# Eight experts' second slots: 16 rows in place of 32, gathered and turned once for all experts

## The chip, the cores and the metric

The program runs on one core of a Trainium2 chip. A core has a matrix engine (TensorE, PE, with its weight loads shown as PEld), three elementwise engines (VectorE or DVE, ScalarE or ACT, GpSimd or POOL), a queue engine that issues most transfers (SyncE, SP), and 16 DMA engines between HBM and on-chip memory. The metric is the device time of one execution in microseconds (us), median of the runs.

## What is computed

A two-layer streaming encoder on 512 tokens of width 1024, all in float32. Each layer adds a mixer of two attention branches and a feed-forward part. Layer 0 has a dense feed-forward, layer 1 a mixture of 8 experts, of which every token takes its two best:

```python
def swiglu(h, w_gate, w_up, w_down):
    return (jax.nn.silu(h @ w_gate) * (h @ w_up)) @ w_down

def moe_swiglu(h, w_router, w_gate, w_up, w_down):
    logits = (h @ w_router).astype(jnp.float32)
    top_v, top_i = lax.top_k(logits, TOP_K)
    top_w = jax.nn.softmax(top_v, axis=-1)
    ...
    for e in range(N_EXPERTS):
        out = out + combine[..., e:e + 1] * swiglu(h, w_gate[e], w_up[e], w_down[e])
```

An expert's gate and up matrices are 1024 x 1408, its down matrix 1408 x 1024. With the reference's own inputs the router sends 131, 132, 113, 119, 120, 126, 142 and 141 tokens to experts 0 to 7 (1024 choices in all).

## The kernel before

Every float32 product is made of rounded parts: x = hi + lo, w = hi + lo, and the result is hi·hi + hi·lo + lo·hi. ACT makes the hi part of a weight tile (`expert_hi`, L1016), DVE the lo part (`expert_lo`, L1375), PE multiplies.

The experts run one after the other, a *section* each. A section goes through 36 weight units of up to 512 KB: units 0 to 23 are gate and up, in three chunks of 4, 4 and 3 blocks of 128 features (4 gate units, then 4 up units for each chunk); units 24 to 35 are down. Twelve raw buffers and six split buffers run ahead of PE: SP loads unit u+12 when the lo part of unit u is done, ACT and DVE split unit u+6 when PE is done with unit u.

Tokens of an expert come in two *slots*: slot 0 has P = 128 rows, slot 1 has TAIL = 32 rows, so one section takes CAP = 160 tokens. Each engine reads the expert's count and takes one of two bodies:

- Up to 128 tokens, *one-slot* (`slots == 1`): the tokens are the stationary operand, and the weights stream past in 512 or 384 columns (`token_products`, L2359 to L2361).
- Over 128, *two-slot*: the weights are stationary and the tokens stream (`feature_products`). The gathered rows lie turned in `xt` in the order slot-1 hi, slot-0 hi, slot-0 lo, slot-1 lo, so that one matmul of 2·CAP = 320 columns (L2384) takes hi and lo past the hi weights, and a second one of CAP = 160 columns (L2386) takes hi past the lo weights. ACT and DVE then add the hi and lo halves (`low_columns`, L1261 and L1262, sums at L1842 and L1848). The down products take 512 columns in either body, three matmuls for slot 0 (L2359 to L2361) and two for slot 1 (L2357, L2358).

A two-slot section has 8 k-steps x 11 blocks x 2 = 176 pairs of such matmuls. If any expert has more than CAP tokens (`most > CAP`), 24 further sections run, for eight experts in three more rounds.

Rows get to an expert so: the router's lists stand in `lists`, a column for each expert and slot; unused rows point to a row of zeros. POOL gathers the rows of section p+2 with an indirect DMA for each slot (L900; two rows only for slot 1 where the expert has up to 128). PE turns them in the down part of section p+1, slot 0 after unit 28 and slot 1 after unit 31 (`TURN_X`, `turn_rows`, eight transposes each, L2345); ACT and DVE take the hi and lo parts from PSUM into `xt` (`turned_x`, L1252 and L1379). In the first section both slots are turned ahead of unit 0. At the end of a section POOL scatters its rows to DRAM (L929), and the last section mixes and normalizes them.

What sets the order: each engine runs its own program in order, with waits on semaphores (`xt_turned`, `xt_lo_ready`, `y_copied`, `tail_summed`, `tail_up` and others). Around the first section it is: DVE makes the lists (L1790), SP has sent the rows to DRAM and now waits for the first gather before it goes on with weights, POOL gathers, PE turns.

## Time and profile before

| | us |
|---|---|
| median of 3 runs | 1550.81 |
| lowest and highest run | 1550.41, 1554.85 |
| span of the profiled execution, first to last instruction | 1550.1 |
| first matmul of an expert's section, from the span's start | 1051.06 |

The profile is a page of totals and a trace of one execution. Its busy times count how long instructions are in flight; matmuls are pipelined, so what a matmul costs PE is read from the distance between the *starts* of neighbours, not from its own duration. "Idle before" names the engine whose event ended a wait. The sections of experts 0, 1, 6 and 7 are two-slot here, those of 2 to 5 one-slot.

### The profile page before, as it was taken

The page shows a single profiled execution, that of the slowest core. Times are in us where ns is not written, and L with a number is a line of the kernel's source. Part 1 is how long each engine was busy: PE and PEld are TensorE (multiplying, and loading weights), DVE is VectorE, ACT ScalarE, POOL GpSimd, SP SyncE. Part 2 cuts the span into 40 slices and gives each one's busy share as a digit, 9 for nine tenths or more (in the row PEclk, how much of TensorE's full clock was granted, in tenths as well). Part 3 has the DMA queues.
Part 4 walks back from the last instruction along what each step waited for, and adds up shares of the span by engine and source line. Part 5 has one row for each costly group of instructions (what it writes and reads, how often), then busy time and mean ns, then how long its engine had stood idle before and what let it go on. Part 6 is the DMA issues. An engine that isn't in the chain of part 4 may idle for free.

```text
span 1550.1 us, 24600 instructions
## 1 busy us (share of the span) xinstructions
PE 1529.5 (99%) x8392; PEld 1321.4 (85%) x8393; DVE 1099.5 (71%) x1784; ACT 872.2 (56%) x1418; POOL 333.7 (22%) x350
## 2 busy tenths in 40 slices
PE   8999999999999999999999999999999999999997
PEld 6888888888999988887888888879898888889895
DVE  7657765758989963436657766776676998887587
ACT  5436665335445442224347764565576888886564
POOL 0204564003544600002015662010000011110000
PEclk9999999999999999999999999999999999999999
DMA  6732212242453233336322112519777999997773
GB/s 221 205 99 69 64 66 82 83 149 84 161 182 131 89 123 91 98 105 153 108 78 80 59 63 88 190 65 327 254 254 256 364 383 373 391 376 267 239 257 132
DMA packets 89793, 265.79 MB, mean 171 GB/s; under 512 B 12497, under 2 KB 22737, under 8 KB 89680
## 3 DMA queue, kind: packets, MB, share of 16 engines
q1 hardware_dynamic: 82864, 248.59, 47.0%
q0 software_dynamic: 6816, 15.74, 3.5%
q8 instruction: 65, 1.06, 0.3%
q14 instruction: 48, 0.39, 0.1%
HBM read 242.84 MB, written 19.83 MB: 169 GB/s over the span
## 4 chain that ended last, share of the span: by engine, by line
PE 93%; DVE 3%; ACT 1%; DMA 1%; issue 1%; SPq 0%; DVEq 0%; ACTq 0%; POOLq 0%
PE ps L1978 14%; PE ps L1983 14%; PE ps L1979 14%; PE ps L2384 8%; PE ps L2359 5%; PE ps L2361 5%; PE ps L2360 5%; PE ps L2386 3%; PE ps L2264 2%; PE ps L2265 2%; PE ps L2272 2%; PE ps L2145 2%; PE ps L2233 2%; PE ps L2234 2%; PE ps L2238 2%; PE ps L2178 1%
## 5 line engine op out<-in xcount | busy, mean ns | idle before, releaser
L973 ACT ACTIVATE w_hi<-raw 128x1024 fp32r<-128x1024 f32 (+1 forms) x124 | 129.3, 1043 | 214.2 <-PE ps L1983 211.1
L1978 PE MATMUL ps<-h_hi,w_hi 128*128 128x512 f32 x544 | 219.9, 404 | 1.0 <-DVE h_lo L1395 0.6
L1979 PE MATMUL ps<-h_lo,w_hi 128*128 128x512 f32 x544 | 212.9, 391 | 0.0
L1983 PE MATMUL ps<-h_hi,w_lo 128*128 128x512 f32 x544 | 212.7, 391 | 0.0
L1375 DVE TENSOR_TENSOR m_lo<-m_raw,m_hi 128x1024 fp32r<-128x1024 f32 x144 | 167.9, 1191 | 58.8 <-ACT m_hi L1016 50.9
L1370 DVE TENSOR_TENSOR w_lo<-raw,w_hi 128x1024 fp32r<-128x1024 f32 (+1 forms) x94 | 112.9, 1201 | 101.6 <-ACT w_hi L973 96.7
L1016 ACT ACTIVATE m_hi<-m_raw 128x1024 fp32r<-128x1024 f32 x144 | 145.3, 1031 | 54.2 <-PE ps L2358 25.9
L2384 PE MATMUL ps<-xt,m_hi 128*128 128x320 f32 x592 | 154.3, 347 | 0.3 <-issue 0.3
L2386 PE MATMUL ps<-xt,m_lo 128*128 128x160 f32 x592 | 140.3, 237 | 0.0
L1983 PEld LDWEIGHTS ps<-h_hi,w_lo 128*128 128x128 f32 x544 | 102.1, 188 | 22.4
L1375 DVE TENSOR_TENSOR m_lo<-h_rows,m_hi 128x1024 fp32r<-128x1024 f32 (+1 forms) x96 | 102.0, 1087 | 22.1 <-ACT m_hi L1016 21.7
L1978 PEld LDWEIGHTS ps<-h_hi,w_hi 128*128 128x128 f32 x544 | 102.6, 189 | 14.4 <-DVE h_lo L1395 1.0
L1979 PEld LDWEIGHTS ps<-h_lo,w_hi 128*128 128x128 f32 x544 | 102.9, 189 | 12.7 <-issue 0.7
L2386 PEld LDWEIGHTS ps<-xt,m_lo 128*128 128x128 f32 x592 | 113.1, 191 | 0.1
L1016 ACT ACTIVATE m_hi<-h_rows 128x1024 fp32r<-128x1024 f32 (+1 forms) x96 | 90.1, 951 | 40.8 <-PE ps L2358 19.7
L2384 PEld LDWEIGHTS ps<-xt,m_hi 128*128 128x128 f32 x592 | 111.1, 188 | 0.9 <-issue 0.8
L900 POOL DMA_INDIRECT xg<-h_dram,lists x18 | 23.9, 1328 | 350.8 <-PE ps L2345 280.7
L728 POOL TENSOR_TENSOR w_lo<-raw,w_hi 128x512 fp32r<-128x512 f32 x64 | 82.7, 1293 | 55.6 <-DVE probs L1509 54.8
L1089 ACT ACTIVATE pT_hi<-ps 128x256 fp32r<-128x256 f32 (+3 forms) x128 | 50.7, 396 | 40.2 <-PE ps L2145 37.2
L1978 PE MATMUL ps<-a_both,w_hi 128*128 128x512 f32 x176 | 68.5, 389 | 0.0
L1979 PE MATMUL ps<-a_both,w_hi 128*128 128x512 f32 x176 | 68.5, 389 | 0.0
L1983 PE MATMUL ps<-a_both,w_lo 128*128 128x512 f32 x176 | 68.5, 389 | 0.0
(371 smaller groups left out, 4066.9 us busy)
## 6 DMA issues: line engine op xcount, KB each, us to landing
m_raw<-moe_g SPq DMA_DIRECT2D x88, 512.0 KB, 5.4
raw<-w_in SPq DMA_DIRECT2D x68, 512.0 KB, 3.3
m_raw<-moe_down SPq DMA_DIRECT2D x56, 512.0 KB, 5.7
raw<-w_gu SPq DMA_DIRECT2D x44, 512.0 KB, 3.9
h_rows<-moe_g SPq DMA_DIRECT2D x32, 512.0 KB, 5.1
h_rows<-moe_g SPq DMA_DIRECT2D x32, 384.0 KB, 4.7
h_rows<-moe_down SPq DMA_DIRECT2D x24, 512.0 KB, 5.6
m_raw<-moe_g SPq DMA_DIRECT2D x24, 384.0 KB, 5.4
```

The lines of the kernel that those rows point to most:

```text
L728: ins = pool.tensor_tensor(lo, raw[:, n % RAW, c0:c1], hi.bitcast(F32), ALU.subtract)
L973: A.activation(split_of(n, 0, cols)[0], raw[:, n % RAW, 0:cols], ACT.Copy).then_inc(hi_ready, 1)
L1016: A.activation(hi_of(u)[:, 0:cols], raw_of(u)[:, 0:cols], ACT.Copy).then_inc(m_hi_ready, 1)
L1370: V.tensor_tensor(lo, raw[:, n % RAW, 0:cols], hi.bitcast(F32), ALU.subtract).then_inc(lo_ready, 1)
L1375: V.tensor_tensor(lo_part(u)[:, 0:cols], raw_of(u)[:, 0:cols], hi_of(u)[:, 0:cols].bitcast(F32), ALU.subtract).then_inc(m_lo_ready, 1)
L1978: E.matmul(ps[:, bank, :], wh, hi, start=first, stop=False)
L1979: E.matmul(ps[:, bank, :], wh, lo, start=False, stop=False)
L1983: return E.matmul(ps[:, bank, :], wl, hi, start=False, stop=final)
L2359: E.matmul(out, hi[:, x, :], wh, start=start, stop=False)
L2360: E.matmul(out, hi[:, x, :], wl, start=False, stop=False)
L2384: E.matmul(ps[:, bank + b, 0:2 * CAP], hi_of(u)[:, at:at + P], xt[:, k, P - TAIL:3 * P + TAIL], start=k == 0, stop=False)
L2386: mm = E.matmul(ps[:, bank + b, 0:CAP], lo_part(u)[:, at:at + P], xt[:, k, P - TAIL:2 * P], start=False, stop=k == KD - 1)
```

## The change

`TAIL` becomes 16, so CAP is 144, and the two gate and up matmuls have 288 and 144 columns. All sizes that follow from CAP or TAIL shrink with it.

The slot-1 rows of all eight experts are 8 x 16 = 128 rows, as many as one turn takes. SP copies the eight lists of 16 into one column `tail_list` (eight small transfers), POOL gathers all 128 rows at once, PE turns them after unit 1 of the first section (`turn_tails`), ACT and DVE split them into `tail_hi` and `tail_lo`. The per-section gather, turn and split of slot 1 go, but for the first section's, which stay as they were with 16 rows, and those of the further rounds. In their place POOL copies 16 columns of `tail_hi` and of `tail_lo` to `xt` (`put_tails`), after PE has turned slot 0 of the next section; a two-slot section waits for that (`tail_put`).

`tail_rows` lie in slot 1 of `y_stage`, `tail_hi` in the place of `entry_hit`, which nothing uses any more by then; `tail_lo` takes the place of a pad.

```diff
-TAIL = 32
+TAIL = 16
...
+        tail_hi = entry_hit[:].rearrange("p j c i -> p (j c i)").rearrange("p (k c) -> p k c", c=EXPERTS * TAIL)
+        tail_rows = y_stage[:, 1, :]
...
# SP
+            sp.wait_ge(lists_ready, 1)
+            for e in range(EXPERTS):
+                sp.dma_start(tail_list[e * TAIL:(e + 1) * TAIL, :], lists[0:TAIL, SLOTS * e + 1, 0:1]).then_inc(tail_listed, 16)
             for sl in range(SLOTS):
                 sp.wait_ge(xg_in[sl], 16)
...
# POOL
-                for sl in range(SLOTS):
+                for sl in range(SLOTS if p == 0 or p >= N_SEC else 1):
...
+            def put_tails(p):
+                mine = slice(p * TAIL, (p + 1) * TAIL)
+                if p == 1:
+                    pool.wait_ge(tail_lo_ready, TAILS_TURNED)
+                pool.tensor_copy(xt[:, :, x_part(0, 1)], tail_hi[:, :, mine])
+                pool.tensor_copy(xt[:, :, x_part(1, 1)], tail_lo[:, :, mine]).then_inc(tail_put, 1)
+                pool.wait_ge(tail_put, p)
...
+                pool.wait_ge(xg_in[0], 16 * (p + 2))
+                pool.wait_ge(xt_turned, 2 * (p + 2))
+                if p + 1 < N_SEC:
+                    put_tails(p + 1)
...
             gather(0)
+            pool.wait_ge(tail_listed, 16 * EXPERTS)
+            pool.indirect_dma_start(out=tail_rows, out_offset=None, in_=h_dram,
+                                    in_offset=bass.IndirectOffsetOnAxis(ap=tail_list[:, 0:1], axis=0)).then_inc(tails_in, 16)
...
# ACT, ahead of the first section (DVE the same for tail_lo)
             turned_x(0, 1, FIRST_TURN_BANKS)
+            for hb in range(2):
+                A.wait_ge(tail_turned, 2 + hb + 1)
+                A.activation(tail_hi[:, 4 * hb:4 * hb + 4, :], ps[:, TAIL_BANK + hb, :].rearrange("p (k c) -> p k c", c=P),
+                             ACT.Copy).then_inc(tail_hi_ready, 1)
...
-                    if u in TURN_X and not last:
-                        turned_x(i * 4 + 4 * (first + 1), TURN_X.index(u))
+                    if u == TURN_X[0] and not last:
+                        turned_x(i * 2 + 2 * (first + 1), 0)
+                    if u == TURN_X[1] and first == N_SEC:
+                        turned_x(i * 2 + (TAILS_TURNED + 2), 1)
...
# PE
+            def turn_tails():
+                E.wait_ge(tails_in, 16)
+                for k in range(KD):
+                    tr = E.transpose(ps[:, TAIL_BANK + k // 4, (k % 4) * P:(k % 4 + 1) * P], tail_rows[:, k * P:(k + 1) * P], ident[:])
...
+                    elif slots > 1:
+                        E.wait_ge(tail_put, i + first)
...
                             E.wait_ge(y_copied, i * SLOTS + (SLOTS * first + SLOTS))
+                            if opening:
+                                E.wait_ge(tail_lo_ready, TAILS_TURNED)
...
+                        if opening and slots > 1 and u == 1:
+                            turn_tails()
...
-                        if u in TURN_X and turn_next:
+                        if turn_next and u in (TURN_X if first == N_SEC else TURN_X[:1]):
```

How the rows of two engines move. First PE in the opening of the two-slot first section, before: turn of slot 0, idle matmuls, turn of slot 1, and then the pairs of unit 0.

```order
L2345 MATMUL ps<-ident,xg 128x128 x8
L1988 MATMUL ps<-idle 128x512 x3
L2345 MATMUL ps<-ident,xg 128x128 x8
L1988 MATMUL ps<-idle 128x512 x2
L2384 MATMUL ps<-xt,m_hi 128x320
L2386 MATMUL ps<-xt,m_lo 128x160
```

Now, at the end of unit 1 (the opening itself keeps its order; `y_stage` is where the tail rows lie):

```order
L2438 MATMUL ps<-xt,m_hi 128x288
L2440 MATMUL ps<-xt,m_lo 128x144
L2399 MATMUL ps<-ident,y_stage 128x128 x8
L2438 MATMUL ps<-xt,m_hi 128x288
L2440 MATMUL ps<-xt,m_lo 128x144
```

The eight transposes of all tails come in behind unit 1, and every pair is narrower.

PE behind unit 31 of a two-slot section, before:

```order
L2357 MATMUL ps<-m_hi,at_both 128x512
L2358 MATMUL ps<-m_lo,at_both 128x512
L2345 MATMUL ps<-ident,xg 128x128 x8
L2359 MATMUL ps<-m_hi,at_hi 128x512
L2360 MATMUL ps<-m_lo,at_hi 128x512
```

Now:

```order
L2411 MATMUL ps<-m_hi,at_both 128x512
L2412 MATMUL ps<-m_lo,at_both 128x512
L2413 MATMUL ps<-m_hi,at_hi 128x512
L2414 MATMUL ps<-m_lo,at_hi 128x512
L2415 MATMUL ps<-m_hi,at_lo 128x512
```

The slot-1 turn is gone here, in each of the seven sections that prepare a next one.

POOL around the first gathers, before (the two gathers of section 0, then those of section 1 with the branch on the count):

```order
L900 DMA xg<-h_dram,lists 128x1024
L900 DMA xg<-h_dram,lists 32x1024
L900 DMA xg<-h_dram,lists 128x1024
L890 TENSOR_LOAD counts
L890 ISA x2
L890 COMPARE_AND_BRANCH
L900 DMA xg<-h_dram,lists 32x1024
```

Now (the copies come from `tail_hi`, which lies in `entry_hit`, and `tail_lo`):

```order
L913 DMA xg<-h_dram,lists 128x1024
L913 DMA xg<-h_dram,lists 16x1024
L961 DMA y_stage<-h_dram,tail_list 128x1024
L913 DMA xg<-h_dram,lists 128x1024
L930 COPY xt<-entry_hit 128x8x16
L931 COPY xt<-tail_lo 128x8x16
L913 DMA xg<-h_dram,lists 128x1024
```

The tails' gather stands between those of section 0 and section 1, and two copies ahead of each later gather.

## Rows read from the trace of the kernel before

**Rows 1.** The page: busy time by engine.

```profile
PE 1529.5 (99%) x8392; PEld 1321.4 (85%) x8393; DVE 1099.5 (71%) x1784; ACT 872.2 (56%) x1418; POOL 333.7 (22%) x350
```

**Rows 2.** Stretches (sections 0 and 3): length, PE, PEld, DVE, ACT, POOL; clock, DMA, GB/s.

```profile
1051.00:1123.00 72.00, 71.94 (x477) 67.55 (x478) 48.38 (x60) 42.51 (x61) 4.29 (x4) 1.00 0.87 300
...
1244.00:1293.00 49.00, 49.00 (x242) 42.13 (x241) 44.10 (x48) 41.11 (x51) 6.05 (x5) 1.00 1.00 385
```

**Rows 3.** Groups of PE, 1040 to 1551: count, busy us, mean ns, idle before.

```profile
L2384 PE MATMUL ps<-xt,m_hi 128*128 128x320 f32 x592 | 154.3, 347 | 0.3 <-issue 0.3
...
L2384 PE MATMUL ps<-xt,m_hi_last 128*128 128x320 f32 x112 | 30.3, 347 | 0.0
...
L2345 PE MATMUL ps<-ident,xg 128*128 128x128 f32 x128 | 16.6, 273 | 1.1 <-DMA xg<-h_dram,lists 1.1
```

**Rows 4.** Timeline in section 0, pairs and weight loads: start us, us, engine, line.

```profile
1051.28 0.19 PEld L2384 LDWEIGHTS ps<-xt,m_hi 128*128 128x128 f32 x1
1051.35 0.35 PE L2384 MATMUL ps<-xt,m_hi 128*128 128x320 f32 x1
1051.39 0.19 PEld L2386 LDWEIGHTS ps<-xt,m_lo 128*128 128x128 f32 x1
...
1051.54 0.19 PEld L2384 LDWEIGHTS ps<-xt,m_hi 128*128 128x128 f32 x1
...
1061.42 0.35 PE L2384 MATMUL ps<-xt,m_hi_last 128*128 128x320 f32 x1
```

**Rows 5.** Timeline of PE, runs of equal matmuls: 512, then 384 columns.

```profile
1100.71 0.39 PE L2361 MATMUL ps<-m_hi,at_lo 128*128 128x512 f32 x1
...
1102.98 0.39 PE L2361 MATMUL ps<-m_hi,at_lo 128*128 128x512 f32 x1
...
1222.96 0.34 PE L2361 MATMUL ps<-m_hi,xt 128*128 128x384 f32 x1
...
1226.96 0.33 PE L2360 MATMUL ps<-m_lo_last,xt 128*128 128x384 f32 x1
```

**Rows 6.** Timeline of PE around the slot-1 turn of section 0.

```profile
1114.55 0.40 PE L2358 MATMUL ps<-m_lo,at_both 128*128 128x512 f32 x1
1114.79 1.04 PE L2345 MATMUL ps<-ident,xg 128*128 128x128 f32 x8
...
1115.89 0.39 PE L2360 MATMUL ps<-m_lo,at_hi 128*128 128x512 f32 x1
```

**Rows 7.** Timelines: the lists and the first gathers; the program's first small transfer.

```profile
1040.70 0.16 DVE L1790 TENSOR_SCALAR lists<-ps 128x16 uint32<-128x16 f32 x1
...
1043.09 1.05 POOL L900 DMA_INDIRECT xg<-h_dram,lists  x1 [6.58 <-DMA h_dram<-h_rows]
...
1047.70 1.09 PE L2345 MATMUL ps<-ident,xg 128*128 128x128 f32 x8 [1.10 <-DMA xg<-h_dram,lists]
...
0.82 0.39 SPq L579 DMA_DIRECT2D gains<-g_mix  x1
```

**Rows 8.** Transfers issued in 0 to 60: count, KB each, us to landing.

```profile
k_lo<-k_lo POOLq DMA_DIRECT2D x8, 128.0 KB, 7.9
...
gains<-g_mix SPq DMA_DIRECT2D x1, 8.0 KB, 1.8
```

**Rows 9.** Timeline of ACT and DVE in the opening, up to unit 6's split.

```profile
1048.39 1.09 ACT L1252 ACTIVATE xt<-ps 128x512 fp32r<-128x512 f32 x2 [3.97 <-PE ps L2345]
...
1051.76 1.28 ACT L1269 ACT_TABLE_LOAD   x1 [1.13 <-issue]
...
1055.19 1.23 DVE L1375 TENSOR_TENSOR m_lo<-m_raw,m_hi 128x1024 fp32r<-128x1024 f32 x1 [2.64 <-ACT m_hi L1016]
```

**Rows 10.** A copy of POOL in the attention part: count, busy us, mean ns.

```profile
L766 POOL CAST q_both<-y_sum 64x512 fp32r<-64x512 f32 x30 | 18.3, 609 | 22.6 <-DVE stat L1498 9.4 <-POOL w_lo L728 3.9 <-DVE probs L1509 3.6
```

**Rows 11.** Timeline at unit 25 of section 0: DVE's up sums, PE's first slot-1 product.

```profile
1098.12 0.65 DVE L1848 TENSOR_TENSOR m_act<-ps,m_other 128x480 f32<-128x480 f32 x1
...
1099.35 0.39 PE L2357 MATMUL ps<-m_hi,at_both 128*128 128x512 f32 x1
```

More of the change, by code:

```diff
@@ L197, in build_kernel @@
         most = sb("most", [P, 1], I32, routed)
+        tail_list = sb("tail_list", [EXPERTS * TAIL, 1], U32, routed)
         routed.close()
@@ L213, in build_kernel @@
         at_lo = sb("at_lo", [P, KFE, P], F32R, expert)
-        sb("expert_pad", [P, D - P], F32, expert)
+        tail_lo = sb("tail_lo", [P, KD, EXPERTS * TAIL], F32R, expert)
         y_stage = sb("y_stage", [P, SLOTS, D], F32, expert)
@@ L289, in build_kernel @@
         xt_turned, xt_hi_ready, xt_lo_ready = sem("xt_turned"), sem("xt_hi_ready"), sem("xt_lo_ready")
+        tail_turned, tail_hi_ready, tail_lo_ready = sem("tail_turned"), sem("tail_hi_ready"), sem("tail_lo_ready")
+        tail_listed, tails_in, tail_put = sem("tail_listed"), sem("tails_in"), sem("tail_put")
         m_silu_ready, m_act_ready = sem("m_silu_ready"), sem("m_act_ready")
@@ L300, in build_kernel @@
         last_rows_ready, last_hi, last_lo, placed, kept = (sem(n) for n in ("last_rows_ready", "last_hi", "last_lo", "placed", "kept"))
-        y_back = [sem(f"y_back{m}") for m in range(2 * TT)]
-        mixed, mix_step, sq_ready, root_ready, inv_ready, scaled, act_out, dve_out = sem("mixed"), sem("mix_step"), sem("sq_ready"), sem("root_ready"), sem("inv_ready"), sem("scaled"), sem("act_out"), sem("dve_out")
+        y_back, X_TILE = x_in, 16
+        mixed, sq_ready, root_ready, inv_ready, scaled, act_out, dve_out = sem("mixed"), sem("sq_ready"), sem("root_ready"), sem("inv_ready"), sem("scaled"), sem("act_out"), sem("dve_out")
         N_SMALL = 5
@@ L368, in build_kernel, with later_tails @@
         ALONE = 3
-        TURN_BANKS, FIRST_TURN_BANKS = (0, 2), (0, 4)
+        TURN_BANKS, FIRST_TURN_BANKS, TAIL_BANK = (0, 2), (0, 4), 6
+        assert EXPERTS * TAIL == P
+        TAILS_TURNED = 4
+        def later_tails(q):
+            return q - N_SEC + 2
         T_MOVES = 2 * len(CHUNKS) + 1
@@ L910, in sent_by @@
                 return 16 * (p if p <= LAST else p - 1)
-            def next_rows(p, second_round):
-                for sl in range(SLOTS):
-                    pool.wait_ge(xg_in[sl], 16 * (p + 2))
-                pool.wait_ge(xt_turned, 4 * (p + 2))
+            def put_tails(p):
[5 more added lines that the diff above has]
+                pool.wait_ge(tail_put, p)
+            def next_rows(p, second_round):
+                pool.wait_ge(xg_in[0], 16 * (p + 2))
+                pool.wait_ge(xt_turned, 2 * (p + 2))
+                if p + 1 < N_SEC:
+                    put_tails(p + 1)
+                else:
+                    pool.wait_ge(xg_in[1], 16 * later_tails(p + 1))
+                    pool.wait_ge(tail_turned, TAILS_TURNED + 2 * (p + 2 - N_SEC))
                 gather(min(p + 2, N_SEC + MORE_SEC - 1), second_round=second_round)
@@ L944, in _ @@
             pool.sem_inc(stage_free, SLOTS)
-            for sl in range(SLOTS):
-                pool.wait_ge(xg_in[sl], 16 * (N_SEC + 1))
+            pool.wait_ge(xg_in[0], 16 * (N_SEC + 1))
+            pool.wait_ge(xg_in[1], 16 * later_tails(N_SEC))
+            pool.wait_ge(tails_in, 16)
             pool.wait_ge(rows_in, 16)
@@ L1348, in _ @@
                     section(0, LAST, SLOTS, last=True)
[L1349 to L1350 removed]
+                turned_x(2 * N_SEC, 0)
+                turned_x(TAILS_TURNED, 1)
                 for u in range(M_SPL):
@@ L1825, in _ @@
             hit_ins.then_inc(last_rows_ready, 1)
+            for hb in range(2):
+                V.wait_ge(tail_hi_ready, 2 + hb + 1)
+                mine = slice(4 * hb, 4 * hb + 4)
+                lo_of(tail_lo[:, mine, :], ps[:, TAIL_BANK + hb, :].rearrange("p (k c) -> p k c", c=P),
+                      tail_hi[:, mine, :]).then_inc(tail_lo_ready, 1)
             def mix(t, c, base):
-                V.wait_ge(y_back[2 * t + c], 16 * (base + 1))
+                V.wait_ge(y_back[2 * t + c], X_TILE + 16 * (base + 1))
                 if c:
@@ L1871, in section @@
                             lo_of(lo, full, hi).then_inc(at_lo_ready, SLOTS // slots)
-                    if u in TURN_X and not last:
-                        turned_x(i * 4 + 4 * (first + 1), TURN_X.index(u))
+                    if u == TURN_X[0] and not last:
+                        turned_x(i * 2 + 2 * (first + 1), 0)
+                    if u == TURN_X[1] and first == N_SEC:
+                        turned_x(i * 2 + (TAILS_TURNED + 2), 1)
                 if last:
@@ L1945, in _ @@
                 V.sem_inc(y_copied, SLOTS)
-                turned_x(4 * N_SEC, 0)
-                turned_x(4 * N_SEC, 1)
+                turned_x(2 * N_SEC, 0)
+                turned_x(TAILS_TURNED, 1)
                 for u in range(M_SPL):
@@ L2410, in one_pass @@
                         continue
-                    if u == 1 and slots == 1:
-                        E.wait_ge(xt_lo_ready, i * 4 + (4 * first + 4))
                     E.wait_ge(m_lo_ready, i * M_UNITS + (first * M_UNITS + u + 1))
@@ L2452, in one_pass @@
                                 E.wait_ge(at_lo_ready, i * 6 + (6 * first + SLOTS + 2 * len(CHUNKS)))
-                            turn_rows(TURN_X.index(u), i * 16 + 16 * (first + 2))
+                            turn_rows(TURN_X.index(u), i * 16 + 16 * (first + 2 if u == TURN_X[0] else later_tails(first + 1)))
             E.br_cond(E.value_load(counts[0:1, 0:1], min_val=0, max_val=T) > P, on_true="first_two", on_false="first_one")
@@ L2497, in _ @@
                 E.wait_ge(kept, TT)
-                for sl in range(SLOTS):
-                    turn_rows(sl, 16 * (N_SEC + 1))
+                turn_rows(0, 16 * (N_SEC + 1))
+                turn_rows(1, 16 * later_tails(N_SEC))
                 with E.Fori(0, MORE_SEC) as i:
```

33 lines of the change are left out of this document (20 added, 13 removed).

## The prediction, made before the changed kernel ran

> **What bounds the kernel now.** I read the page first: PE is busy 99% of the span, no other engine over 71% [rows 1]. So a gain has to shorten PE's own work, and a loss has to make PE wait. Next the busy time by stretch, for the experts' sections alone: in a two-slot section PE is busy 71.94 of 72.00 us, in a one-slot section 49.00 of 49.00, at a granted clock of 1.00, the upper of the two levels (2.4 GHz) [rows 2]. Then the groups of PE: the idle time before the gate and up matmuls is 0.3 us over all sections, before the turns 1.1 us, the wait for the very first gather [rows 3]. The reader is to see that every PE interval taken out of a section comes off the end, until some other engine is late. Last the timeline, because busy time misleads here: the 320-column matmul shows 0.35 us in flight, but the next 320-column one starts 0.26 us later, with a 160-column one in between [rows 4]. I count starts only.
>
> **The narrower pairs.** There are 592 + 112 = 704 pairs [rows 3], four two-slot sections of 176. From the second pair (1051.35) to the 41st (1061.42) 39 pairs take 10.07 us, 0.2582 us each [rows 4]. What part of that hangs on columns? Runs of equal matmuls give the price of a column: ten steps of 512 columns take 2.27 us, 0.2270 each, and 23 steps of 384 take 4.00 us, 0.1739 each [rows 5]; that is 0.0531 us for 128 columns, 0.415 ns a column. By this line a 320-column step is 0.1739 - 64 x 0.000415 = 0.1473 us, and a 160-column step would be 0.081. They add up to 0.228, not to 0.258. The weight loads tell where the rest is: they start alternately 0.11 us apart (1051.28 to 1051.39) and 0.15 us apart (1051.39 to 1051.54) [rows 4], and 128-column transposes, each with a load of its own, also step at 0.11 us ((1.04 - 0.27) / 7) [rows 6]. So 0.15 is the 320-column step and 0.11 is a load that the 160-column matmul is too short to cover: 0.1473 + 0.111 = 0.258, the pair as measured.
>
> Hence 288 columns save 32 x 0.415 = 13.3 ns of a pair, and 144 instead of 160 save nothing, as the load behind them already sets that step. The pair becomes 0.2449 us; 704 x 0.0133 = 9.4 us. The bounds: 0 if the pair is held by something else altogether, and 48 x 0.415 = 19.9 ns, 14.0 us, if all 48 columns count. I take 9.4, as it alone reproduces 0.258 from rows.
>
> The Trainium skill has two rules here, on the page TensorE: Matmul & The Clock Gate. Its section on LDWEIGHTS gives a load as its columns over 1.2, an estimate of 107 ns for 128, whatever streams past; the trace agrees (0.11 us), and this rule speaks against half of the narrowing. Its section Back-to-back issue gap gives columns / 2.4 + 2.5 ns for a warm matmul alone; by that a pair would be 205 ns, which the trace contradicts (258), and the saving 20 ns a pair, the first rival below.
>
> **The turns.** Around the slot-1 turn of section 0, from the last matmul ahead of it (1114.55) to the second one behind (1115.89), pass 1.34 us [rows 6]; two 512-column steps would be 0.454, so a turn costs PE 0.886 us. There are 16 turns now (128 transposes) [rows 3]. Seven slot-1 turns go, the one of all tails comes: 6 x 0.886 = 5.3 us. Bounds: 4.6 to 5.9, should the new turn between narrow pairs cost nothing extra or twice as much. ACT's and DVE's two narrow evictions go with each turn; neither bounds a section, so that is worth nothing.
>
> **The new waits in the opening, and why I price them at zero.** Behind DVE's lists (done at 1040.86) SP issues eight small transfers; one takes 0.39 us to issue [rows 7] and 1.8 us to land [rows 8]: 1040.9 + 8 x 0.39 + 1.8 = 1045.8. Behind them on SP stand the weight loads of units 7 to 11, which waited for the first gather (1047.70) anyway. POOL then gathers the tails. The first gather, also of 128 rows, took from 1043.09 to 1047.70, 4.6 us, until PE moved [rows 7]; with busy queues a transfer of POOL took 7.9 us [rows 8]. So the tails land between 1050.4 and 1053.7. PE asks for them after units 0 and 1, 16 pairs, at 1051.06 + 16 x 0.245 = 1054.98: 1.3 to 4.6 us to spare. I take no stall; the first gather is the nearer row. Landing later costs one for one.
>
> ACT stands at the tails' turn, in front of its whole first section. The turn ends near 1055.9, two evictions of 128x512 took 1.09 us, loop entry 1.13, and from table load to the finished lo part of unit 6 it took 1051.76 to 1056.42, 4.66 us [rows 9]: 1062.8. PE needs unit 6 at 1051.06 + 0.89 + 6 x 8 x 0.245 = 1063.7, so 0.9 us remain, and the units behind come every 1.96 us while ACT and DVE need about 1.2. DVE's `tail_lo` is done by about 1058, and PE asks for it at unit 4, 1059.8. Price zero, at worst 1 us.
>
> **POOL's copies.** No row shows POOL copying 8 x 16 elements; a cast of 512 per partition took 0.61 us [rows 10], so two copies lie between 0 and 1.2 us. They start when PE has turned slot 0 after unit 28; at least 36 matmuls of 0.227 us, 8.2 us, follow before the next section asks for `tail_put`. POOL is busy 4.29 of 72 us [rows 2]. What queues behind the copies is the gather for the section after, a section early. Price zero at both ends.
>
> **One tight place.** In unit 25 PE's first slot-1 product needs DVE's up sums. They ended at 1098.77, and PE came at 1099.35: 0.58 us [rows 11]. If ACT and DVE pace that chunk alone, PE now comes 8 units x 6 pairs x 0.0133 = 0.64 us earlier, a stall of 0.06 us in each of four sections; the sums also shrink from 480 to 432 columns. Zero to 0.3 us in all; I take zero.
>
> **Sum.** 9.4 + 5.3 = 14.7 us off a span of 1550.1: 1535.4. The median of the runs lies 0.7 us over that span (1550.8), so 1536.1 us, 0.95% faster.
>
> **The rivals.**
> - *Every column counts.* PE's pair shrinks in proportion to its streamed columns plus a fixed overhead: 14.0 + 5.3 = 19.3, 1531.5 us. For it: a fixed 58 ns a pair also gives 0.258. Against it: the 0.11 us between loads, the same as for transposes. The page named above has the rule (issue gap) that would give this.
> - *The pair doesn't move.* Something that rows 4 don't separate holds 0.258; only the turns gain: 1545.5 us. Against it: 384 and 512 columns do differ as streams should [rows 5].
> - *Weights late in the one-slot sections.* The DMA engines are busy 1.00 there at 385 GB/s [rows 2]. If that is their limit, the four sections give back the turn: 4 x 0.886 = 3.5, 1539.6 us. Against it: PE shows no wait at that share, and the slot-1 gathers' bytes go.
> - *Tails late.* The gather lands after 1054.98. Five us late: 1541.1 us. 94 of its 128 rows are the same row of zeros, which no row here prices.
> - *Overflow, the slower side.* From 145 tokens for one expert on, `most > CAP` runs 24 further sections of 72 - 176 x 0.0133 - 0.89 = 69 us each (the stretch of section 0 [rows 2] less the two gains), some 1,650 us: about 3,190 us. Against it: the reference's largest expert has 142, so two tokens would have to be routed otherwise and all to one expert.
>
> **How the numbers follow.** A measurement of this kernel tells apart about 0.3%, 4.7 us: faster is below 1546.2. Chances: forecast 0.76, every column 0.07, no change of the pair 0.05, weights late 0.04, tails late 0.05, overflow 0.01, a loss that I don't see 0.02. Forecast's own range is 1534 to 1538, from the bounds of the turns, the opening and the tight place. The range for all is 1531 to 1541: it takes in the first and third rival and tails late by up to 5 us, and leaves out about 0.1. Faster is everything but overflow, the unseen loss and half of the unmoved pair, whose time lies at the bound: 0.94. Same is that half and some of the unseen loss: 0.04; slower the rest: 0.02.
>
> **What would show it.** Right: the distance from 288-column start to 288-column start is 0.245 us, weight loads alternate 0.11 and 0.134 apart, 80 transposes of gathered rows in place of 128, none after unit 31, the turn of all tails near 1055 without a wait ahead of it, a two-slot section near 69 us and a one-slot one near 47.4. Wrong: a pair at 0.238 or 0.258; a wait of PE for the tails' DMA, or for `tail_put` at a section's start; ACT waiting on PE in the opening for so long that unit 6 comes late; DVE's up sums as the releaser of PE in unit 25.

## The result: 1542.2 us, a gain of 9.5 us where 14.7 were forecast

| | median | runs | ratio to before (95%) |
|---|---|---|---|
| before | 1551.67 us | 1550.41 to 1554.85 (4) | |
| changed | 1542.16 us | 1541.60 to 1544.22 (4) | 0.994 (0.9927 to 0.9953) |

The sign was right, the size was not: the time lies 1.2 us above the top of the range and 6.1 above the forecast. The profiled execution has a span of 1539.9 us, 10.2 under the one of before, where the forecast had 1535.4.

The page of the changed kernel, against [rows 1]:

```profile
PE 1517.9 (99%) x8344; PEld 1309.4 (85%) x8345; DVE 1093.9 (71%) x1772; ACT 867.9 (56%) x1406; POOL 331.6 (22%) x358
```

The groups of PE from 1040 us on (count, busy us, mean ns, idle before), against [rows 3]:

```profile
L2438 PE MATMUL ps<-xt,m_hi 128*128 128x288 f32 x592 | 147.6, 342 | 1.1 <-DVE m_lo L1414 0.8 <-DVE xt L1418 0.3
...
L2392 PE MATMUL ps<-ident,xg 128*128 128x128 f32 x72 | 9.4, 273 | 1.2 <-DMA xg<-h_dram,lists 1.2
...
L2399 PE MATMUL ps<-ident,y_stage 128*128 128x128 f32 x8 | 1.1, 280 | 1.2 <-DMA y_stage<-h_dram,tail_list 1.2
```

PE still sets the time, and the work went where it should: 80 transposes of gathered rows in place of 128. But two idle times are new, and they stand in the right-hand column: 1.2 us ahead of the tails' turn, and 0.8 us ahead of a pair, released by DVE's `m_lo`. Each is at one place.

**The first place, the opening.** The timeline of SP's queue (start us, us, engine, line; idle time before in brackets):

```profile
1042.69 5.04 SPq L648 DMA_DIRECT2D tail_list<-lists  x8
1050.35 0.33 SPq L583 DMA_DIRECT2D h_rows<-moe_g  x1
```

POOL's timeline, the gather of the tails:

```profile
1050.37 0.94 POOL L961 DMA_INDIRECT y_stage<-h_dram,tail_list  x1 [2.18 <-DMA tail_list<-lists]
```

And PE's, the last pair of unit 1 and the tails' turn:

```profile
1056.81 0.23 PE L2440 MATMUL ps<-xt,m_lo 128*128 128x144 f32 x1
1058.19 1.09 PE L2399 MATMUL ps<-ident,y_stage 128*128 128x128 f32 x8 [1.16 <-DMA y_stage<-h_dram,tail_list]
```

The eight small transfers keep SP's queue for 5.04 us, 0.63 each. POOL waits for them until 1050.37, and in that moment SP starts the weight loads. The transfers of this stretch (count, KB, us from issue to landing):

```profile
y_stage<-h_dram,tail_list POOLq DMA_INDIRECT x1, 7.8
```

PE has done units 0 and 1 at 1057.0 and stands until 1058.19.

**The second place, the way into the last section.** DVE's timeline, from its last operation of section 6:

```profile
1457.19 1.21 DVE L1934 TENSOR_TENSOR y_stage<-ps,m_other 16x1024 f32<-16x1024 f32 x1 [0.35 <-ACT m_other L1357]
1464.43 1.22 DVE L1414 TENSOR_TENSOR m_lo<-m_raw,m_hi 128x1024 fp32r<-128x1024 f32 x1 [6.03 <-ACT m_hi L1048]
```

PE's, the first pair of unit 6:

```profile
1465.71 0.40 PE L2438 MATMUL ps<-xt,m_hi 128*128 128x288 f32 x1 [0.80 <-DVE m_lo L1414]
```

DVE is 6.03 us without an operation of its own. The releaser that the view names, ACT's `m_hi`, had been ready since 1461.9; in this gap DVE leaves the loop, loads `most` and `counts` and branches, and from the first branch (1458.21) to the next instruction (1463.58) pass 5.37 us. Before, the same way took 4.38 us. The timeline of before, PE's first pair of the last section and that sum of DVE:

```profile
1461.42 0.31 PE L2384 MATMUL ps<-xt,m_hi 128*128 128x320 f32 x1
...
1465.65 1.21 DVE L1887 TENSOR_TENSOR y_stage<-ps,m_other 32x1024 f32<-32x1024 f32 x1 [0.36 <-ACT m_other L1318]
```

PE's first pair of the last section in the changed kernel:

```profile
1452.96 0.29 PE L2438 MATMUL ps<-xt,m_hi 128*128 128x288 f32 x1
```

DVE's sum stands 4.23 us behind that pair in both traces, so the slot-1 turn that is gone moved both engines alike. Two things differ: the branch took 1.0 us longer here, and the 48 pairs of units 0 to 5, behind which PE asks for unit 6, take 48 x 11.8 ns = 0.6 us less.

**A third place that the change doesn't touch.** The stretch from 10 to 16 us (length; PE, PEld, DVE, ACT, POOL; clock, DMA share, GB/s):

```profile
10.00:16.00 6.00, 5.07 (x14) 3.72 (x15) 5.61 (x8) 5.31 (x9) 0.00 (x0) 0.72 0.98 282
```

The granted clock is 1.00 there in the first trace of before. Here it is at the lower level for 3.4 us behind a wait of PE for its first weights, and PE is 1.8 us behind from then on, 0.2 by the wait and 1.6 by the clock.

So the account from 1535.4 to 1539.9, by the starts of PE's matmuls: 1.3 for the tails, 1.0 for the last section, 1.8 at the start, and 1.1 since the pairs saved 8.3 us in place of 9.4 (below); together 5.2, which is 0.7 more than there is to explain. As much is won back behind the last pair, from which it is 42.8 us to the end of the span in place of 43.5; the second trace of before (`e0_before`) has 42.8 there too, so that is no gain of the change. From the span to the time it is 1.7 us in this execution (1541.6) and 1.7 to 1.9 in all others, where my sum has 0.7; that is 1.0 more, and 0.6 is the lead of the median over the profiled execution.

### The profile page after: what moved, and what is told of

It is laid out like the page before. It is cut to its first block, busy times and chain, and to the rows that moved or that the text cites. A ratio compares the mean times of both kernels' runs of the same rounds, so it can differ in the third digit from the quotient of the medians.

```text
span 1539.9 us, 24431 instructions
## 1 busy us (share of the span) xinstructions
PE 1517.9 (99%) x8344; PEld 1309.4 (85%) x8345; DVE 1093.9 (71%) x1772; ACT 867.9 (56%) x1406; POOL 331.6 (22%) x358
## 3 DMA queue, kind: packets, MB, share of 16 engines
q8 instruction: 65, 1.06, 0.3%
## 4 chain that ended last, share of the span: by engine, by line
PE 92%; DVE 3%; issue 1%; ACT 1%; DMA 1%; SPq 0%; DVEq 0%; ACTq 0%
PE ps L2025 14%; PE ps L2026 14%; PE ps L2030 14%; PE ps L2438 7%; PE ps L2413 5%; PE ps L2415 5%; PE ps L2414 5%; PE ps L2440 3%; PE ps L2311 2%; PE ps L2312 2%; PE ps L2319 2%; PE ps L2192 2%; PE ps L2280 2%; PE ps L2281 2%; PE ps L2285 2%
## 5 line engine op out<-in xcount | busy, mean ns | idle before, releaser
L2438 PE MATMUL ps<-xt,m_hi 128*128 128x288 f32 x592 | 147.6, 342 | 1.1 <-DVE m_lo L1414 0.8
L2440 PE MATMUL ps<-xt,m_lo 128*128 128x144 f32 x592 | 136.1, 230 | 0.0
L930 POOL CAST xt<-entry_hit 128x128 fp32r<-128x128 f32 x7 | 4.9, 705 | 283.5 <-PE ps L2392 283.5
```

Of the source, the lines that this page charges most:

```text
L2438: E.matmul(ps[:, bank + b, 0:2 * CAP], hi_of(u)[:, at:at + P], xt[:, k, P - TAIL:3 * P + TAIL], start=k == 0, stop=False)
L2440: mm = E.matmul(ps[:, bank + b, 0:CAP], lo_part(u)[:, at:at + P], xt[:, k, P - TAIL:2 * P], start=False, stop=k == KD - 1)
```

## Experiments

Two theories. **Mine:** the forecast holds where it counts intervals of PE; what is missing are the two waits and what follows them. **The rival:** the pairs or the turns never paid, because the new copies, the packing or the memory behind them cost PE something spread over all sections. Ratios are to the kernel before, run beside it on the same chip.

### The kernel before against itself

> The kernel before, once more. In its first trace the granted clock was 1.00 from 0 to 30 us; in the changed kernel's trace it stood at 0.72 between 10 and 16 us (at 0.50 for 3.4 us of it) and the starts of the matmuls fell 1.65 us behind there, in code that the change doesn't touch. Theory: whether the clock falls there hangs on when the first weights land, in any kernel, so this run too can show 0.50 near 12 us and is then 1.7 us longer than its first trace (span near 1551.8). Rival: the fall belongs to the changed kernel; then every run of the kernel before shows 1.00 there and a mean granted clock of 0.998, against 0.995 to 0.997 of the four runs of the changed kernel.

1549.47 us, ratio 0.9991 (0.9981 to 1.0), span 1548.5; its granted clock does not fall at 12 us. Two sets of runs of one kernel can be 0.1% apart, which is the measure for all that follows. A low clock at the start is not the changed kernel's: the second profile of the changed kernel, `a1_again`, shows it at 12 us too, and so does `e3_second144`, which is the kernel before but for one width; in `e5_swap`, with the opening of the changed kernel, it is missing. It is a thing of single executions, some 1.6 us where it happens. What decides it is not shown: `e2_first288` has as long a wait of PE at this place as `e3_second144` (1.1 us) and no low clock behind it.

### Narrow slots alone

```diff
-TAIL = 32
+TAIL = 16
-        sb("expert_pad", [P, D - P], F32, expert)
+        sb("expert_pad", [P, D + P], F32, expert)
```

> The kernel before with second slots of 16 rows and nothing else (each section still gathers and turns its own second slot). Theory: the pairs step 0.2465 us on average as in the changed kernel, 704 x 0.0117 = 8.2 us less; PE then stands some 0.5 to 1 us at unit 6 of the last section, since DVE's way into that section is not shorter; so 7.2 to 7.7 us faster than before, ratio near 0.995. Rival: if the wait at the last section comes from the gathers or copies of the changed kernel, it is not here and the gain is the full 8.2; if the pairs were slowed by POOL's copies, the pair is 0.245 here and the gain 9.4.

1542.03 us, ratio 0.9943 (0.9929 to 0.9956). Laid beside the kernel before start by start, PE gains in the two-slot sections alone, 8.2 us. The pair is 246.4 ns as in the changed kernel, so POOL's copies don't slow it. The expected wait at the last section is not there, but for another reason than the rival's: DVE's branch took 3.70 us in this execution. The heavy result is the time: **the narrowing alone is as fast as the whole change.** Packing the tails gains nothing net in the changed kernel's median.

### The last section's entry

The two bodies in the other order; the lines that stand for the further rounds are left out:

```diff
-            with V.If(crowded > CAP):
+            with V.If(crowded <= CAP):
+                with V.If(V.value_load(counts[0:1, LAST:N_SEC], min_val=0, max_val=T) <= P):
+                    section(0, LAST, 1, last=True)
...
+            with V.Else():
...
-            with V.Else():
-                with V.If(V.value_load(counts[0:1, LAST:N_SEC], min_val=0, max_val=T) <= P):
-                    section(0, LAST, 1, last=True)
...
```

> The changed kernel with the two bodies behind DVE's question whether a further round is needed in the other order in the code, so that the path that runs follows the loop directly instead of lying behind the long body of the other path. Same work. Theory: DVE's 5.3 us between the branch (1458.21) and its next instruction (1463.58) are the fetch of far code; behind the loop it is under 2 us, the lo part of unit 6 of the last section is done before 1463, PE doesn't wait there, and the time is 0.9 us less. Rival: the time is a price of any branch out of a loop; then DVE's gap stays at 4.4 to 5.3 us and PE's wait of 0.8 us with it.

1542.21 us, ratio 0.9941 (0.9927 to 0.9954). DVE's timeline at the same place:

```profile
1458.37 1.21 DVE L1934 TENSOR_TENSOR y_stage<-ps,m_other 16x1024 f32<-16x1024 f32 x1 [0.35 <-ACT m_other L1357]
1461.94 1.22 DVE L1414 TENSOR_TENSOR m_lo<-m_raw,m_hi 128x1024 fp32r<-128x1024 f32 x1 [2.36 <-ACT m_hi L1048]
```

Its idle time falls from 6.03 to 2.36 us (the branch itself from 5.37 to 0.08; what is left ends when ACT's `m_hi` is ready), and PE waits at unit 6 no longer. The far jump was the cost: the branch takes 0.08 us in all five traces with the bodies swapped, 3.6 to 6.5 in the eleven others, and the branch on `counts` behind it, over the shorter one-slot body, takes 0.21 in those eleven. The time did not move, and the trace says why. The tails came later here (PE waited 2.8 us), and the clock fell with that (the stretch behind, columns as above):

```profile
1056.00:1063.00 7.00, 6.33 (x31) 6.33 (x32) 1.82 (x3) 4.09 (x6) 0.00 (x0) 0.54 1.02 414
```

From there on the opening was the suspect, not for its 1.2 us but for what a longer wait sets off.

### Getting the list there sooner

```diff
-            for e in range(EXPERTS):
+            for e in range(0, EXPERTS, 2):
                 sp.dma_start(tail_list[e * TAIL:(e + 1) * TAIL, :], lists[0:TAIL, SLOTS * e + 1, 0:1]).then_inc(tail_listed, 16)
...
+            A.wait_ge(lists_ready, 1)
+            for e in range(1, EXPERTS, 2):
+                A.dma_start(tail_list[e * TAIL:(e + 1) * TAIL, :], lists[0:TAIL, SLOTS * e + 1, 0:1]).then_inc(tail_listed, 16)
             A.wait_ge(gap_ready, 1)
```

> The changed kernel with every second one of the eight small list transfers issued on ACT's queue, behind its first four row copies, in place of SP's. Theory: one such transfer takes its queue 0.63 us, so the last is issued at 1045 in place of 1047.7 and has landed by 1047.5; POOL starts the gather of the tails when its second gather is issued, at 1048.2 in place of 1050.4, ahead of the weight loads that start at 1050.4; it lands by 1053 to 1056, before PE asks at 1057.0. PE's wait of 1.2 us ahead of the tails' turn goes, and the time falls by 1.2 us. Rival: the gather's 7.8 us are the price of 94 equal rows and not of the weight loads beside it: then it lands at 1056.0 and the wait goes all the same; or the gather itself must wait for the first gathers to land at 1050.3: then nothing changes. Theories differ in the landing time: 4.6 us after issue (idle queues) or 7.8.

1544.41 us, ratio 0.9954 (0.9941 to 0.9968): 2.2 us above the changed kernel, and every run above every run of the swapped one. The wait for the tails is gone, but PE waits elsewhere (its timeline):

```profile
1046.42 0.90 PE L2055 MATMUL ps<-ident,xs 128*128 128x128 f32 x3 [5.01 <-ACT x_rows L1043]
```

Behind the four issues (0.62 to 0.85 us each) ACT's row copies came late, PE's banks came free late, and the granted clock stood at 0.50 for 10.2 us, from 1041.8 on, inside the wait. PE starts its first section 6 us later than in the kernel before, so this run does not show what the earlier list alone is worth. I had not named what is queued behind them on ACT, though that is what a new wait needs first. Two facts stay: the last small transfer was issued at 1043.0 and POOL was released at 1047.1, 4.1 us later (3.2 in the changed kernel), so landing takes 3 to 4 us, not 1.8; and the gather, issued with the weight loads once more, took 7.6 us.

### Holding the weights back until the tails are in

```diff
             for sl in range(SLOTS):
                 sp.wait_ge(xg_in[sl], 16)
+            sp.wait_ge(tails_in, 16)
             for u in range(M_EARLY, M_RAW):
```

> The changed kernel, but SP starts the weight loads of units 7 to 11 only when the tails have landed (one wait more on SP, no other edit). Theory: the tails' gather took 7.6 to 9.2 us in three runs because those loads start within 0.5 us of it; alone it takes the 4.6 us of the first gather, so it has landed before PE asks behind unit 1; PE does not wait, the granted clock does not fall in the opening (mean 0.998 as in the kernel before, against 0.995 to 0.997 in nine runs of the changed kernel), and what is left to lose is the 0.9 us at the last section: 1549.5 to 1551 less 8.3 less 5.3 plus 0.9 is 1537 to 1538. Rival: the 8 to 9 us are the gather's own (94 of its 128 rows are one row); then PE still waits 1 to 3 us, the weights come late on top, and the time is 1542 or more.

1538.08 us, ratio 0.9917 (0.9904 to 0.9931), 4 us less than the changed kernel. The gather among the transfers of this trace, and then PE's timeline at the turn:

```profile
y_stage<-h_dram,tail_list POOLq DMA_INDIRECT x1, 4.3
```

PE:

```profile
1055.68 0.23 PE L2441 MATMUL ps<-xt,m_lo 128*128 128x144 f32 x1
1055.75 1.03 PE L2400 MATMUL ps<-ident,y_stage 128*128 128x128 f32 x8
```

4.3 us without the weight loads, 7.6 to 9.6 beside them (six traces): the equal rows don't cost it, the company does. PE doesn't wait, the clock stays at 1.00 through the opening, and the weights are nowhere late. The wait at the last section is still there in this trace (0.8 us).

With both edits, this one and the swapped bodies:

> The same with the two bodies behind DVE's last question in swapped order. Theory: the two losses are independent, so 0.8 to 0.9 us less than with the late weights alone: 1536 to 1537, which is the predicted sum for the changed kernel but for the pairs' 1.2 us. Rival: the swap alone gave nothing measurable (1542.2 against 1542.2), so PE's wait at the last section is hidden in something else and both runs are equal.

1537.96 us, ratio 0.9916 (0.9903 to 0.993), span 1536.1. Neither of PE's new waits is left, yet the medians with and without the swap are equal. From the start of DVE's `y_stage` sum to that of `m_lo` pass 7.2 and 7.3 us in the two traces of the packed kernels that wait there (the changed kernel and the one above), 5.8 and 5.7 in two that don't (`a1_again` and `e12_later`): the far branch takes 3.6 to 6.5 us from one execution to the next, and PE waits only on the long ones. That holds for the kernel before as well. PE's first pair of unit 6 of the last section in `e2_first288` and `e3_second144` (below), which still turn every second slot:

```profile
1465.40 0.40 PE L2384 MATMUL ps<-xt,m_hi 128*128 128x288 f32 x1 [0.79 <-DVE m_lo L1375]
```

and

```profile
1477.69 0.41 PE L2384 MATMUL ps<-xt,m_hi 128*128 128x320 f32 x1 [0.46 <-DVE m_lo L1375]
```

Their branches took 5.05 and 5.67 us. With the wide pairs of `e3_second144` the longer branch gave the smaller wait. The wait is real, some 0.8 us with the narrow pairs and a branch of 5.0 to 5.4 us; in a median of five it can't be seen, and two of the five runs without the swap lie below all five with it, so a gain from the swap is not shown.

### Asking later, and the changed kernel once more

```diff
-                        if opening and slots > 1 and u == 1:
+                        if opening and slots > 1 and u == 2:
                             turn_tails()
```

> The changed kernel with the turn of all tails behind unit 2 of section 0 in place of unit 1, nothing else. Theory: PE asks 1.97 us later, so a wait of 1.2 us goes and one of 2.8 us shrinks to 0.8; the clock mostly stays up; ACT and DVE still finish unit 6 before PE needs it (2.5 us to spare in the changed kernel's first trace, some 0.5 left). Time between that with the weights held back (1538.1) and the changed kernel (1542.2): 1538 to 1540. Rival: what is won at the turn is lost at unit 4 (its banks are those of the tails' turn, 1.97 us behind it in place of 3.9) or at unit 6; then 1541 or more with a new wait of PE there.

1538.06 us, ratio 0.9918 (0.9904 to 0.9931). No wait at unit 4 or 6. The gather took 9.4 us, and PE, asking 2 us later, still waited for it (PE's timeline):

```profile
1055.77 0.23 PE L2440 MATMUL ps<-xt,m_lo 128*128 128x144 f32 x1
1057.05 1.09 PE L2399 MATMUL ps<-ident,y_stage 128*128 128x128 f32 x8 [1.06 <-DMA y_stage<-h_dram,tail_list]
```

but behind these 1.06 us the clock stays at 1.00. Another means, the same time as with the weights held back, so the loss is the lateness itself.

> The changed kernel once more. Its first trace shows a wait of 1.2 us for the tails and no lower clock behind it; two other traces with the same opening show waits of 2.8 and 3.3 us and the granted clock at 0.50 for 6.8 and 3.4 us right behind. Theory: the wait lies between 1 and 3 us from run to run, and the longer ones are followed by the lower clock, which costs as much again; so this trace shows a wait of 1 to 3 us, the mean clock of the runs is 0.995 to 0.997, the time 1541.5 to 1544. Rival: the lower clock at 12 us of the first trace is what the changed kernel always has; then it is there again and the opening runs at 1.00.

1541.45 us, ratio 0.993 (0.9917 to 0.9944). PE's timeline at the turn:

```profile
1055.78 0.23 PE L2440 MATMUL ps<-xt,m_lo 128*128 128x144 f32 x1
1059.16 1.26 PE L2399 MATMUL ps<-ident,y_stage 128*128 128x128 f32 x8 [3.15 <-DMA y_stage<-h_dram,tail_list]
```

The stretch behind it:

```profile
1060.00:1063.30 3.30, 3.30 (x17) 3.30 (x16) 1.30 (x2) 2.47 (x5) 0.00 (x0) 0.50 1.03 420
```

A wait of 3.15 us, then 3.3 us at half the clock, which cost 1.6 more: some 4.8 us at one place. Its single runs lie at 1537.9 (two) and 1541.5 to 1543.9 (three), as if the loss fell due in some executions and not in others. Only the slowest of them, with a mean clock of 0.995, has a trace; the two at 1541.5 show 0.997 and 0.998 like the two quick ones, so what they lost is not shown. So both theories of this pair of runs hold a part: the low clock at 12 us is chance, the wait for the tails is the kernel's own, and it is longer than in the first trace.

### What a pair costs

The pair is the largest term of the sum, so I took it apart. `e2_first288` and `e3_second144` are the kernel before, `e4_second80` is the changed one, each with the width of one matmul changed and each run once; `e9` to `e11` stand on the version with both repairs and move the start of the moving operand or widen the second matmul. The edits, in the order of the table below (the first two against the kernel before, the third against the changed one; `e11` has both of the last two):

```diff
-ps[:, bank + b, 0:2 * CAP], hi_of(u)[:, at:at + P], xt[:, k, P - TAIL:3 * P + TAIL]
+ps[:, bank + b, 0:2 * CAP - 32], hi_of(u)[:, at:at + P], xt[:, k, P - TAIL:3 * P + TAIL - 32]
...
-ps[:, bank + b, 0:CAP], lo_part(u)[:, at:at + P], xt[:, k, P - TAIL:2 * P]
+ps[:, bank + b, 0:CAP - 16], lo_part(u)[:, at:at + P], xt[:, k, P - TAIL:2 * P - 16]
...
-ps[:, bank + b, 0:CAP], lo_part(u)[:, at:at + P], xt[:, k, P - TAIL:2 * P]
+ps[:, bank + b, 0:CAP - 64], lo_part(u)[:, at:at + P], xt[:, k, P - TAIL:2 * P - 64]
...
+XB = 96
-            return slice(P + part * P, 2 * P + part * P)
+            return slice(XB + TAIL + part * P, XB + TAIL + P + part * P)
-            return slice(3 * P, 3 * P + TAIL) if part else slice(P - TAIL, P)
+            return slice(XB + TAIL + 2 * P, XB + 2 * TAIL + 2 * P) if part else slice(XB, XB + TAIL)
...
-ps[:, bank + b, 0:CAP], lo_part(u)[:, at:at + P], xt[:, k, P - TAIL:2 * P]
+ps[:, bank + b, 0:CAP + 16], lo_part(u)[:, at:at + P], xt[:, k, P - TAIL:2 * P + 16]
```

> The kernel before with the first matmul of each pair 288 columns in place of 320, the second still 160. It leaves out the lo parts of the second slot's rows. Theory (a weight load sets the second step): the pair goes from 0.258 to 0.2465 us as in the changed kernel, all of the saving. Rival (every column counts): two thirds of it, 0.2505.

> The kernel before with the second matmul of a pair 144 columns in place of 160 (the first still 320, start at column 96). It leaves out the low weights' product with the last 16 tokens of the first slot. Theory (a weight load sets the second step): the pair stays at 0.258 us. Rival (every column counts): 16 x 0.415 = 6.6 ns less, 0.2517. If the width 144 itself disturbs, it is uneven and above 0.258.

> The changed kernel with the second matmul of each pair 80 columns in place of 144; it leaves out the low weights' product with 64 of the tokens of the first slot. Theory (the next weight load sets that step): the pair stays at 0.2465 us and the time doesn't move. Rival (every column counts): 64 x 0.415 = 27 ns less a pair, 0.220, 18.7 us in all.

> The last kernel (weights behind the tails, bodies swapped), with the four parts of the turned rows 16 columns further left in their tile, so that both matmuls of a pair begin at column 96 in place of 112; widths stay 288 and 144. Theory: in the kernel before cut to 288 and 160 columns the pair stepped evenly 0.240 us, with a start at column 96; in the changed kernel 0.244 to 0.254, with a start at 112; if the start makes the difference, the pair is 0.240 here, 704 x 0.0065 = 4.6 us less: near 1533.4. Rival: the start doesn't matter but the width of the second matmul does (160 against 144); then the pair stays at 0.2465 and the time at 1538.

> The same kernel without the shift (start at column 112), with the second matmul of a pair 160 columns wide in place of 144. The 16 columns more add the product of the low weights with the low parts of 16 tokens, a term that belongs to the exact product. Theory of the start: the pair stays uneven, 0.2465 us or some ns more, 1538 to 1540. Rival, the width: 0.240 us, 1533.4.

> Both: start at column 96 and a second matmul of 160 columns, the widths and the start of the cut kernel before that stepped 0.240 us. Either theory gives 0.240 us a pair and 1533.4; if it is 0.2465 here too, it is neither the start nor the width, but that the cut kernel writes 288 of 320 columns of its banks.

Two starts of a first matmul, 80 pairs apart, in section 0 of each (PE's timeline: start us, us), in the order of this table. The distance over 80 is the pair; the last column is the mean of the pairs in sections without a wait or a low clock (258.2 in the kernel before).

| kernel | widths | start column | 80 pairs | mean pair |
|---|---|---|---|---|
| changed | 288, 144 | 112 | 19.74 us | 246.4 ns |
| `e2_first288` | 288, 160 | 96 | 19.20 | 239.9 |
| `e3_second144` | 320, 144 | 96 | 20.80 | 259.8 |
| `e4_second80` | 288, 80 | 112 | 19.52 | 243.7 |
| `e9_shift` | 288, 144 | 96 | 19.56 | 244.2 |
| `e10_wide` | 288, 160 | 112 | 19.52 | 243.8 |
| `e11_shift_wide` | 288, 160 | 96 | 19.20 | 239.9 |

The changed kernel:

```profile
1063.75 0.35 PE L2438 MATMUL ps<-xt,m_hi 128*128 128x288 f32 x1
...
1083.49 0.35 PE L2438 MATMUL ps<-xt,m_hi 128*128 128x288 f32 x1
```

`e2_first288`:

```profile
1063.91 0.32 PE L2384 MATMUL ps<-xt,m_hi 128*128 128x288 f32 x1
...
1083.11 0.32 PE L2384 MATMUL ps<-xt,m_hi 128*128 128x288 f32 x1
```

`e3_second144`:

```profile
1063.88 0.36 PE L2384 MATMUL ps<-xt,m_hi_last 128*128 128x320 f32 x1
...
1084.68 0.36 PE L2384 MATMUL ps<-xt,m_hi 128*128 128x320 f32 x1
```

`e4_second80`:

```profile
1063.82 0.37 PE L2438 MATMUL ps<-xt,m_hi 128*128 128x288 f32 x1
...
1083.34 0.37 PE L2438 MATMUL ps<-xt,m_hi 128*128 128x288 f32 x1
```

`e9_shift`:

```profile
1063.72 0.34 PE L2440 MATMUL ps<-xt,m_hi 128*128 128x288 f32 x1
...
1083.28 0.34 PE L2440 MATMUL ps<-xt,m_hi 128*128 128x288 f32 x1
```

`e10_wide`:

```profile
1063.72 0.33 PE L2439 MATMUL ps<-xt,m_hi 128*128 128x288 f32 x1
...
1083.24 0.33 PE L2439 MATMUL ps<-xt,m_hi 128*128 128x288 f32 x1
```

`e11_shift_wide`:

```profile
1063.68 0.32 PE L2440 MATMUL ps<-xt,m_hi 128*128 128x288 f32 x1
...
1082.88 0.32 PE L2440 MATMUL ps<-xt,m_hi 128*128 128x288 f32 x1
```

That every column counts is out: 80 columns in place of 144 save 2.7 ns a pair, not 27, and 144 in place of 160 save nothing anywhere. My own rule is half right. The second matmul's width gives nothing, as said. But 32 columns off the first give 18.3 ns (258.2 to 239.9, everything else the same), not 13.3; and what the change did besides, a start at column 112 and a second width of 144, costs 6.5 ns again. Both have a part: start 96 with 144 columns 244.2, start 112 with 160 columns 243.8, both undone 239.9 and even. So the 11.8 ns that the change gained are near my 13.3 by two errors that cancel. What in the chip makes 144 columns, or a start at 112, uneven is not settled by these runs.

`e9`, `e10` and `e11` took 1536.32, 1535.89 and **1533.06 us**, ratios 0.9902 (0.9886 to 0.9919), 0.9899 (0.9882 to 0.9915) and 0.9888 (0.9872 to 0.9905). The last beats both kernels: weights behind the tails, bodies swapped, rows at column 96, second matmul 160 columns wide.

`e2_first288` took 1541.56 us and `e3_second144` 1556.36; the latter has the low clock at 12 us and the wait at the last section besides its pairs. `e4_second80` shows more than the pair. It took 1569.38 us, and the stretch of its last section and what follows says why:

```profile
1468.00:1525.00 57.00, 57.00 (x251) 56.71 (x251) 29.52 (x33) 24.67 (x37) 0.00 (x0) 0.50 0.55 180
```

The granted clock fell behind a wait of 2.0 us at unit 6 and stayed at 0.50 for 57 us with PE busy throughout. In the opening of the same trace, behind a wait of 3.3 us for the tails, it was back after 3.4.

## Why the prediction missed, step by step

- **The narrower pairs**, 9.4 us: measured 704 x (258.2 - 246.4) = 8.3. A term mis-sized by 1.1. The prices behind it were further off than their sum, as the table shows: the 0.415 ns a column from [rows 5] comes from runs of equal matmuls and is not what a column costs in a pair with a load on either side (0.57), and narrowing the second matmul was not free but dear.
- **The turns**, 5.3 us: right. Each removed turn shows as a step of 0.89 us between `e1_narrow` and `e8_both`, seven of them, and the tails' turn costs 0.8: 5.4 in all. The bounds, 4.6 to 5.9, don't follow from their condition: a turn of the tails for nothing gives 7 x 0.886 = 6.2, one of twice the price 5 x 0.886 = 4.4. A one-slot section is down to the forecast 47.4 us with PE busy throughout:

```profile
1239.00:1286.40 47.40, 47.40 (x231) 40.74 (x230) 43.13 (x45) 40.03 (x47) 4.12 (x5) 1.00 1.02 393
```

- **The opening waits, priced at zero: the step that failed.** The time at which PE asks was right (16 pairs behind the start). The landing was not, by three terms. An issue takes 0.63 us and not 0.39, since I took it from a row of another kind [rows 7]. A landing takes 3 to 4 us and not 1.8 [rows 8]. And the gather takes 7.6 to 9.6 us: I had the 7.9 of busy queues as the bound and took the 4.6 of the first gather as "the nearer row", though the sum itself let the weight loads of units 7 to 11 start with the landing of the first gather (1047.70), in the middle of the tails' gather. In the traces both were issued within 0.6 us of each other. The nearer row was the one with the same company. In the first trace 4.6 us to spare, less 2.8 for the list and 3.2 for the gather, plus 0.3 by which PE came later, leave the wait of 1.2: either error alone would have left PE in time. Where the gather takes 9.2 to 9.6 us, it all but uses up the spare time by itself.
- **The rival "tails late"** was the case that came, and I gave it 0.05. Its price, one for one, was too low as well: the lower clock came on top of the longer waits (in three traces with 2.8 to 3.3 us the clock fell to 0.50 within the wait or right behind it; in two with 1.1 and 1.2 us it did not). Two means of taking the lateness away, or most of it, give 1538.1 both, so it costs 3.4 to 4.1 us of the median. The Trainium skill, page TensorE: Matmul & The Clock Gate, section HAM oscillation — how this bites in real kernels, describes this pattern, matmuls at 1.2 GHz behind a wait for a transfer; the trace of `a1_again` agrees (0.50 from 1060.0 to 1063.3).
- **The last section's entry** was no step of mine at all. I worked out for unit 25 that narrower pairs bring PE 0.64 us earlier, and did not ask the same for unit 6 of the last section, which DVE finished with 0.6 us to spare in the trace of before (1473.13 against 1473.78). It was the time of the wider pairs that covered DVE's way, not the turns: `e2_first288` has the narrower pairs with every turn in its place and waits 0.8 us.
- **Span to median**, 0.7: 1.7 to 1.9 in every run here. I compared the span of one execution with the median of others.
- Right as priced: POOL's copies (0.3 to 1.3 us each, the two together a little over the bound of 1.2, and nobody waits for `tail_put`), unit 25 (no wait), unit 6 in the opening (in time even with the later turn), weights in the one-slot sections (DMA share 1.02, no wait), no overflow.

With the pairs and the offset as measured the forecast would have been 1536.1 + 1.1 + 1.0 = 1538.2, and that is what the packed kernel takes once its tails are in time (1538.1).

## What to carry over

Price a new transfer by a row with the same company: ask what else is issued while it is under way, and take the row that had that beside it. A wait of the engine that sets the time costs more than its length where the clock falls behind it: here 1.6 us on top of 3.15. And before the critical engine's steps are made shorter, list who used their time as cover, at the first and at the last turn of the loop above all.

## What the runs showed of the hardware

- An indirect gather of 128 rows took 4.3 us with no weight load beside it and 7.6 to 9.6 us when the first weight load (512 KB) was issued at most 0.6 us ahead of it and four more within the next two. The Trainium skill, page DMA: Bandwidth & Descriptors, section Latency and other measured facts, lets the latency of HBM rise from 0.2 to 2 us under load; an estimate from that would be some 2 us more, and the traces show 3 to 5.
- Eight transfers of 16 partitions with 4 bytes each took 0.63 us each to issue on SP and 0.62 to 0.85 on ACT, and 3 to 4 us from the last issue until POOL was released.
- One branch on DVE over a long body took 3.6 to 6.5 us, differing by execution (eleven traces); with the body that runs directly behind it, 0.08 (five traces).
- A start of the moving operand at column 112 in place of 96, and a width of 144 in place of 160, each made a 288-column pair 2 to 4 ns slower and uneven.
- After a wait of 2.0 us the granted clock stayed at 0.50 for 57 us with PE busy, in the kernel with the narrowest pairs (80 columns); after the waits of 2.8 to 3.3 us for the tails, in this kernel too, the low clock lasted 3.4 to 6.8 us.
